# Moving first-tile weight splits to GpSimd in a grouped mixture-of-experts encoder, and splitting tile rows ahead of the result copy

### Which function is being tuned?

```python
def grouped_moe(x, w_router, b_router, w_gate, w_up, w_down):
    scores = jax.nn.sigmoid(xt @ w_router)
    ...                                   # top-1 group of 4, top-2 experts inside it -> gates
    for e in range(N_EXPERTS):
        h = jax.nn.silu(xt @ w_gate[e]) * (xt @ w_up[e])
        y = y + gates[:, e:e + 1] * (h @ w_down[e])
```

### What does the change do?

GpSimd makes the low parts of the first tile's up weights, behind the clearing of `xg` and ahead of the first gather. Tile 1's up units are loaded in the router's stretch, in turns with tile 2's gate units. VectorE makes the low parts of the first down weights where it made those of the first up weights, so it makes none of them in the first iteration, and tile 1's down units are loaded there. In every iteration ScalarE splits two down units and the first half of the next tile's rows ahead of `rows(t - 1)`, and VectorE takes the half of the next tile's rows between two down units. `s_lo["U"]` and `s_lo["D"]` count the low parts done, `s_hi` the high parts.

```diff
--- before.py
+++ after.py
@@ -1682,6 +1682,8 @@
             sp.wait_ge(s_o, 24)
             sp.wait_ge(s_log, NT)
             for i in range(4):
+                sp.wait_ge(s_lo["U"], i + 1)
+                sp.dma_start(unit_dst("U", i), unit_src("U", 1, i)).then_inc(s_raw["U"][i], 16)
                 sp.wait_ge(s_raw["G"][i], 32)
                 sp.dma_start(unit_dst("G", i, 2), unit_src("G", 2, i)).then_inc(s_raw["G"][i], 16)
 
@@ -1833,6 +1835,9 @@
 
             pool.wait_ge(s_o, 24)
             done(nc.gpsimd.memset(xg[:], 0.0))
+            for i in range(4):
+                pool.wait_ge(s_hi["U"], i + 1)
+                nc.gpsimd.tensor_tensor(wl_["U"][i][:], raw["U"][i][:], f32(wh_["U"][i][:]), ALU.subtract).then_inc(s_lo["U"], 1)
             pool.wait_ge(s_idxtab, 1)
             nc.gpsimd.tensor_copy(idx_g[:], idx_tab[:, 0:1]).then_inc(s_idxg, 1)
             pool.wait_ge(s_idxg, 1)
@@ -2081,10 +2086,9 @@
                     sp.dma_start(unit_dst(X, i), unit_src(X, e, i)).then_inc(s_raw[X][i], 16)
 
 
-            for X in "UD":
-                for i in range(4):
-                    sp.wait_ge(s_lo[X], i + 1)
-                    sp.dma_start(unit_dst(X, i), unit_src(X, 1, i)).then_inc(s_raw[X][i], 16)
+            for i in range(4):
+                sp.wait_ge(s_lo["D"], i + 1)
+                sp.dma_start(unit_dst("D", i), unit_src("D", 1, i)).then_inc(s_raw["D"][i], 16)
             load("U", 2)
             for i in range(4):
 
@@ -2262,10 +2266,10 @@
                 silu(t)
                 if not last:
                     high("G", t + 1)
-                rows(t - 1)
                 high("D", t, (0, 1))
                 if not last:
                     x_high(t + 1, 0)
+                rows(t - 1)
 
             x_high(0, 0)
             x_high(0, 1)
@@ -2319,27 +2323,24 @@
             def iteration(t, last):
                 x_low(t, 1)
                 hidden(t - 1)
-                if first_iteration(t):
-                    low_part("D", 0, (0, 1))
-                    h_low(0)
-                    low_part("D", 0, (2, 3))
-                else:
+                if not first_iteration(t):
                     low_part("D", t - 1, (2, 3))
-                    h_low(t - 1)
+                h_low(t - 1)
                 low_part("U", t)
                 if not last:
                     low_part("G", t + 1)
-                low_part("D", t, (0, 1))
+                low_part("D", t, (0,))
                 if not last:
                     x_low(t + 1, 0)
+                low_part("D", t, (1,))
 
             def gate_slot(j):
                 return psum[7][:, j * MAX_TILES:(j + 1) * MAX_TILES]
 
-            low_part("U", 0, (0,))
+            low_part("D", 0, (0,))
             x_low(0, 0)
             x_low(0, 1)
-            low_part("U", 0, (1, 2, 3))
+            low_part("D", 0, (1, 2, 3))
             low_part("G", 1)
             dve.wait_ge(s_gslots, 1)
             then(nc.vector.tensor_copy(gate_tab[:], gate_slot(0)))
```

### What does the profiler show before the change?

How to read it: one execution, slowest core, us unless ns; L and a number is a source line. 1 busy time by engine, 2 the same in 40 slices (tenths; PEclk the granted TensorE clock), 3 DMA queues, 4 the chain that set the end, 5 groups by cost and what they waited for, 6 DMA issues and landing times. The chain is left out here.

```text
span 811.5 us, 12644 instructions
## 1 busy us (share of the span) xinstructions
PE 736.1 (91%) x3799; PEld 607.6 (75%) x3799; DVE 584.5 (72%) x975; ACT 482.3 (59%) x874; POOL 265.6 (33%) x293
## 2 busy tenths in 40 slices
PE   3999989998899789999998299999999999999985
PEld 3898878877788577767787177888887777777862
DVE  6974355555545676777675879999988888888757
ACT  3344345555544656676035347888878778888635
POOL 3133266655654233334421024222222222222111
PEclk9999999999999969999996589999999999999998
DMA  9724220222025673212734649999999999999763
GB/s 342 250 87 149 98 78 2 79 65 65 2 65 179 211 308 117 70 49 78 290 124 174 241 138 363 384 375 390 396 379 385 376 375 365 388 384 375 284 207 155
DMA packets 71484, 179.35 MB, mean 221 GB/s; under 512 B 11687, under 2 KB 28071, under 8 KB 71444
## 3 DMA queue, kind: packets, MB, share of 16 engines
q1 hardware_dynamic: 66692, 166.34, 54.4%
q0 software_dynamic: 4752, 12.51, 6.2%
HBM read 153.20 MB, written 30.42 MB: 226 GB/s over the span
## 5 line engine op out<-in xcount | busy, mean ns | idle before, releaser
L2300 DVE TENSOR_TENSOR eDl<-rawD,eDh 128x1024 fp32r<-128x1024 f32 x68 | 80.3, 1221 | 12.0 <-ACT eDh L2229 11.8
L1265 POOL TENSOR_SCALAR me<-me,mrec 128x512 f32<-128x512 f32 (+1 forms) x48 | 64.9, 1354 | 55.4 <-DVE mrec L1444 55.4
L2300 DVE TENSOR_TENSOR eUl<-rawU,eUh 128x1024 fp32r<-128x1024 f32 x68 | 78.8, 1220 | 4.5 <-ACT eUh L2229 2.3
L2300 DVE TENSOR_TENSOR eGl<-rawG,eGh 128x1024 fp32r<-128x1024 f32 x64 | 75.6, 1221 | 7.0 <-ACT eGh L2229 6.7
L2424 POOL DMA_INDIRECT acc_rows<-yg,idx_s x16 | 29.7, 1859 | 134.1 <-ACT yg L2254 134.1
L2229 ACT ACTIVATE eGh<-rawG 128x1024 fp32r<-128x1024 f32 x64 | 65.5, 1058 | 6.9 <-DMA rawG<-in_w_gate 5.8
L1071 ACT ACTIVATE pT_h<-bank 128x512 fp32r<-128x512 f32 (+1 forms) x48 | 25.2, 526 | 73.9 <-PE bank L781 73.9
L1450 DVE TENSOR_TENSOR pT_l<-bank,pT_h 128x512 fp32r<-128x512 f32 (+1 forms) x48 | 28.9, 602 | 50.2 <-ACT pT_h L1071 50.2
L2229 ACT ACTIVATE eDh<-rawD 128x1024 fp32r<-128x1024 f32 x64 | 64.0, 1056 | 0.0
L2143 PE MATMUL bank<-eGh,xgT_h 128*128 128x512 f32 x136 | 56.8, 417 | 7.6 <-DVE xgT_l L2305 6.5
L2229 ACT ACTIVATE eUh<-rawU 128x1024 fp32r<-128x1024 f32 x64 | 62.7, 1052 | 0.0
(11 more groups left out here) (343 smaller groups left out, 2184.7 us busy)
## 6 DMA issues: line engine op xcount, KB each, us to landing
rawG<-in_w_gate SPq DMA_DIRECT2D x68, 512.0 KB, 14.9
rawU<-in_w_up SPq DMA_DIRECT2D x68, 512.0 KB, 11.7
rawD<-in_w_down SPq DMA_DIRECT2D x68, 512.0 KB, 13.1
wb_raw<-in_w_in SPq DMA_DIRECT2D x8, 512.0 KB, 4.7
wo_raw<-in_w_o SPq DMA_DIRECT2D x8, 512.0 KB, 7.5
xln_rows<-res SPq DMA_DIRECT2D x6, 512.0 KB, 3.9
dqk_high<-st_h SPq DMA_DIRECT2D x8, 384.0 KB, 2.3
dqk_low<-st_l SPq DMA_DIRECT2D x8, 384.0 KB, 3.3
```

The lines of the kernel that those rows point to most:

```text
L1265: nc.gpsimd.tensor_scalar(e, e, mrec[:, g % NSB:g % NSB + 1], None, ALU.mult).then_inc(m_p, 1)
L2300: nc.vector.tensor_tensor(wl_[X][i][:], raw_of(X, t, i)[:], f32(wh_[X][i][:]), ALU.subtract).then_inc(s_lo[X], 1)
```

### How long did it take before?

| what | value |
|---|---|
| measured time, median of 3 | 813.57 us (813.0 to 815.25) |
| profiled execution: its own time | 813.27 us |
| profiled execution: span of the trace | 811.5 us |
| TensorE matmul busy | 736.1 us (91%) |
| VectorE busy | 584.5 us (72%) |
| ScalarE busy | 482.3 us (59%) |
| GpSimd busy | 265.6 us (33%) |
| DMA moved | 179.35 MB, mean 221 GB/s |
| chain that ended last, largest shares | PE 18%, DMA 15% (rawG<-in_w_gate 14%) |

### What was expected?

The prediction took the tile loop as bound by TensorE from 513 to 585 us and by weight loads from 605 to 735 us. Its terms, -5.5 + 2 + 1 = -2.5 us, gave 811.0 us, range 806.5 to 817.0.

### What happened to the run time?

Run time went up by 0.66%.

The changed kernel takes 820.48 us (median of 9 runs, 816.5 to 824.29) against 815.25 us for the kernel before, measured beside it (812.58 to 818.72). The ratio is 1.0066, 95% interval 1.0044 to 1.0089: slower by about 5.4 us.

The account below looks back on a forecast made before the run.

Parts of the forecast that it names:

- that GpSimd's subtractions would not slow VectorE: In the router's stretch: four added GpSimd subtractions, about 9.6 us, were expected not to slow VectorE.
- That the subtractions end before the first gather is due: In the router's stretch, where GpSimd only waits: its four subtractions, about 9.6 us, were expected to end before the first gather.
- Loading the next tile's weights earlier, -5.5 us: Tile 1's down weights, 2.1 MB, leave the load-saturated stretch of the tile loop, worth 5.5 us at 380 GB/s.
- The first gather held up by the early loads, +1 us: Before the tile loop: the first gather meets a loaded DMA, costing 1 us.
- The later result copy, +2 us once: In the tile loop: scatters and gathers queued behind them start about 2.5 us later; tile 3's gather costs about 2 us once.
- the strongest way to the slower side, 818 us: In the tile loop: a gather-to-next-gather cycle through the later copy outlasts the tile's period, giving 818 us; chance of slower 0.24.
- The price of 0.5 us times 14 tiles: In the tile loop, in the 818 us case: TensorE waits about 0.5 us in each of 14 tiles.

### Why was the prediction wrong?

The forecast was 811.0 us (806.5 to 817.0), 2.5 us faster; the kernel became 5.4 us slower, to 820.48 us, outside the range.

**Main cause.** GpSimd's four subtractions delay the router's VectorE chain, on which the first gather and so the whole tile loop wait. With these subtractions alone added to the kernel before, no load and no copy moved, the kernel took 824.52 us against 815.23 us, ratio 1.0103 (1.0064 to 1.0141). From the router's first VectorE operation to its index table it is 12.51 us before, and 21.10 us both in the changed kernel and with the subtractions alone. The added 8.59 us lie in four comparisons that took 0.20 to 0.23 us and now take 2.27 to 2.40 us each, the time of a GpSimd subtraction.

**The step that failed: that GpSimd's subtractions would not slow VectorE.** The sum put nothing on it, where the runs show 8.59 us. The one like operation that had been read was GpSimd's subtraction `wb_l<-wb_raw,wb_h` in the attention stage, 2.39 us from 112.96 us. VectorE is indeed undisturbed there in the kernel before:

```profile
114.38 0.69 DVE L1450 TENSOR_TENSOR pT_l<-bank,pT_h 128x512 fp32r<-128x512 f32 x1 [1.74 <-ACT pT_h L1071]
```

But this operation has one operand in PSUM (`bank`). The comparisons of the router read both operands from SBUF, like GpSimd's own two, and those are the ones that stretch. So that row was of another form than the operations that were to run beside it. That the operand's memory makes the difference is not shown by a run of its own, as none changes that alone. The trace held a warning: GpSimd's small index copy takes 0.18 us at 482.24 us, between two VectorE operations, and 1.43 us at 516.46 us, beside VectorE's subtractions in the tile loop:

```profile
482.24 0.18 POOL L2411 COPY idx_g<-idx_tab 128x1 int32<-128x1 int32 x1 [14.12 <-DVE gate_tab L2347]
...
515.49 2.36 DVE L2300 TENSOR_TENSOR eDl<-rawD,eDh 128x1024 fp32r<-128x1024 f32 x2
516.46 1.43 POOL L2411 COPY idx_g<-idx_tab 128x1 int32 x1
```

That looks like one engine holding up the other, though spans on GpSimd are rough.

The Trainium skill has a rule for this in "SBUF — State Buffer", section "Who interferes with whom": a VectorE instruction with two SBUF inputs contends with a GpSimd instruction that reads SBUF, and whichever comes first holds the shared pair for its whole instruction. The traces agree, with 2.27 to 2.40 us for each comparison that met a subtraction and 0.69 us for the operation with one SBUF input.

**That the subtractions end before the first gather is due.** They did, at 459.2 us, ahead of the index table at 469.9 us, but they had pushed that table back themselves. In the kernel before it came 12.51 us after the start of the router, and in the changed kernel the subtractions end 10.4 us after it. By these two lengths, an estimate, they would have fitted without the delay too, with 2.1 us to spare.

**Loading the next tile's weights earlier, -5.5 us.** Right in sign, too large. With only the down loads made early, without GpSimd, the kernel was 2.8 us faster (ratio 0.9966, 0.9947 to 0.9985), and its trace gains only 1.1 us in the tile loop. Another 1.6 us lies behind the loop, where the granted TensorE clock was 0.57 for 4 us in the trace of the kernel before and 1.00 here; that this came from the loads is not shown. I counted the moved bytes at the transfer rate and took the loop to be a plain queue of bytes. But TensorE's idle time between 605 and 735 us stayed (4.1 us before, 4.4 us with the early loads), and the pace of 18.8 us a tile held from the same tile on: the lead at the start wasn't carried through.

**The first gather held up by the early loads, +1 us.** Did not come. From its issue to the first transpose it took 476.25 - 471.28 = 4.97 us after and 464.29 - 459.47 = 4.82 us before. The DMA engines were busy for a share of only 0.23 there, against 0.26 before: by then the early loads had passed.

**The later result copy, +2 us once.** What it does in the trace is what the forecast named as the strongest way to the slower side, 818 us: transposed rows, split, copy, scatter, next gather close a cycle, which sets a period of about 18.3 us from tile 4 on, and TensorE waits for 12 gathers. It is not what made the kernel slower. With the moved copy alone the time was 815.05 us against 815.23 us, ratio 0.9999 (0.9980 to 1.0017): it loses about 0.45 us a tile where TensorE set 17.8 us and wins about as much where the load pace was 18.8 us. The price of 0.5 us times 14 tiles there left out that the later tiles had this time to spare. The chain that ended last, now 14% gathers, names what paces the loop, not what the change cost.

**The sum as it came out.** From the router's start to the end the traces show +8.6 us in the router and about -1.1 us behind it, together 7.5 us; the timed difference is 5.4 us (3.6 to 7.3). The traces are one execution each, the changed kernel's (823.99 us) among the slowest of its nine. How the small gain splits between early loads and moved copy in the changed kernel stays open: with the copy put back to its old place the ratio was 1.0096 (1.0062 to 1.0130), which overlaps the 1.0066 (1.0044 to 1.0089) of the whole change.

### What carries over to other kernels?

Before work goes to an idle GpSimd, look at what VectorE does in that stretch: many short operations on two SBUF operands, on the critical path, can each pay a whole GpSimd instruction, as four did here. Look for the cost in operations that have grown longer, since the held-up operations showed as busy here and no wait named them, and compare the same operation by form, operand memory included. A change of what ends the chain isn't a cost by itself: compare periods tile by tile.

### What did the runs show of the hardware?

A VectorE comparison of 128x24 elements took 2.37 us instead of 0.20 us beside a GpSimd subtraction of 128x1024. Four subtractions in a row let four comparisons through in 9.4 us, one for each. GpSimd itself was not slowed: 9.37 us for four, against 2.39 us for one in the kernel before.

In all six traces TensorE starts the last tile's down products after an idle of 1.41 us. In four of them the granted clock was then the lower of its two levels (1.2 and 2.4 GHz) for about 3 us, and a matmul took 0.63 us instead of 0.39 us; in the other two it stayed at the higher level. From the last row transposes to the end it was 59.6 to 59.9 us in the four and 58.2 to 58.3 us in the two. So two traces can differ by about 1.6 us there, and one of the two shorter ends belongs to the kernel with the subtractions alone, which leaves this stretch as it was.
